# Two stacked blocks on one core: sublayer boundaries worked in halves, and wide products in one more feed-forward block

### Which function is being tuned?

```python
def first_block(x, c, ...):
    c_act = jax.nn.silu(c)
    for l in range(DEPTH):                       # DEPTH = 2
        mod = (c_act @ w_ada[l] + b_ada[l])[:, None, :]
        shift_a, scale_a, gate_a, shift_f, scale_f, gate_f = jnp.split(mod, 6, axis=-1)
        h = rmsnorm(x, g_mix_pre[l]) * (1.0 + scale_a) + shift_a
        y = hybrid_mixer(h, ...)
        x = x + gate_a * rmsnorm(y, g_mix_post[l])
        h = rmsnorm(x, g_ffn_pre[l]) * (1.0 + scale_f) + shift_f
        x = x + gate_f * rmsnorm(swiglu(h, w_gate_up[l], w_down[l]), g_ffn_post[l])
    return x

def swiglu(h, w_gate_up, w_down):                # 1024 -> 2 x 2816 -> 1024
    g, u = jnp.split(h @ w_gate_up, 2, axis=-1)
    return (jax.nn.silu(g) * u) @ w_down
```

### Which lines change?

F1 uses the wide products in the chunks "second" and c2 to c9 (`wide`), with the copies and additions that go with them. Its gate rows are summed after the last chunk, since their banks are now in use before. At the three modulated boundaries the squares and the residual are made in halves of 512 features, the half's square of a result starting when its half is multiplied; the first blocks of the second tile are shifted on VectorE and then copied and split, with no part on GpSimd; idle products fall from 6 and 5 to 3 and 1. Before F0, the rounding and the split of the first weights of F0 come behind the gate's weights and the first residual. In M1 one weight unit's split and one group's transposed rows move by a step. The diff, cut:

```diff
@@ -445,7 +446,7 @@
         def wide(p, tag):
 
 
-            return folded(p) and tag in ("second", "loop")
+            return folded(p) and tag in ("second", "loop") or p == "F1" and tag in ("second", *chunks_of(p))
 
         def unscaled(p):
 
...
@@ -751,6 +752,8 @@
                         s = slice(k * D + c * 512, k * D + c * 512 + 512)
                         mm = mm3(B[4 + 2 * t + c], lh[:, k, t, :], ll[:, k, t, :],
                                  alternating(hi[:, s]), alternating(lo[:, s]), first and k == 0, last and k == 1)
+                        if half and k == 1 and c == 0:
+                            mm.then_inc(tensor_step, st.step(half))
                 return mm
 
             def into_y_pair(p, names, parts, first, last, before):
...
@@ -765,7 +768,8 @@
                         end = last and t == 1 and i == 1
                         follower = next_of.get(p) if end and unscaled(next_of.get(p)) else None
                         halfway = (lambda: transposes(following[p], xn, 0)) if end and modulated(following.get(p)) else None
-                        mm = into_y_tile(t, *units[i], lh, ll, first and i == 0, last and i == 1, follower, halfway)
+                        half = f"{p}.y{t}.0" if last and i == 1 and modulated(following.get(p)) else None
+                        mm = into_y_tile(t, *units[i], lh, ll, first and i == 0, last and i == 1, follower, halfway, half)
                         if t:
                             mm.then_inc(unit_multiplied, st.step(names[i], unit_multiplied))
                     if last and t == 0:
...
@@ -836,14 +840,14 @@
                         pe.wait_ge(job_summed, st.at("M1.acc_scale"))
                         sum_columns("M1.cols_scale", acc_scale, B[banks[1]])
                     else:
-                        idle_products(6, spare)
+                        idle_products(3, spare)
                     second = by_tokens(unit(True), 1, banks, n)
                     split = st.units(st.r + RING, 0)
                     second(0, p, "rounded")
                     transposes(p, xn, 1)
                     pe.wait_ge(unit_split, split)
                     second(0, None, "rest")
-                    idle_products(5, spare)
+                    idle_products(1, spare)
                     if p == "M1":
                         pe.wait_ge(vector_step, st.at("M1.ada2"))
                     first(1, p).then_inc(unit_multiplied, st.step(names[0], unit_multiplied))
...
@@ -920,7 +924,7 @@
 
                 def body(tag, prev):
                     back = 1 if tag == "loop" else 0
-                    if folded(p):
+                    if folded(p) or p == "F1":
                         pe.wait_ge(vector_step, st.at(f"{p}.{prev}.gate_joined", back))
                     else:
                         pe.wait_ge(scalar_step, st.at(f"{p}.{prev}.silu", back))
...
@@ -930,7 +934,7 @@
                         stationary_wide(UP_BANKS, f"{p}.{tag}.up")
                     else:
                         stationary(B[0], f"{p}.{tag}.gate")
-                        pe.wait_ge(vector_step, st.at(f"{p}.{prev}.{'up_joined' if folded(p) else 'mul'}", back))
+                        pe.wait_ge(vector_step, st.at(f"{p}.{prev}.{'up_joined' if folded(p) or p == 'F1' else 'mul'}", back))
                         stationary(B[1], f"{p}.{tag}.up")
 
                 def down(tag, prev, back, first):
...
@@ -942,10 +946,11 @@
                         pe.wait_ge(vector_step, st.at(f"{p}.{(names[-1], 'last')[i]}.act"))
 
                 (first_pair_folded if folded(p) else first_pair)(p, (0, 1), (f"{p}.first.gate", f"{p}.first.up"))
-                if folded(p):
+                if wide(p, "second"):
                     def halfway():
                         pe.wait_ge(vector_step, st.at(f"{p}.first.mul"))
-                        spread_inverse(p, B[2])
+                        if folded(p):
+                            spread_inverse(p, B[2])
                     stationary_wide(GATE_BANKS, f"{p}.second.gate", halfway)
                 else:
                     stationary(B[3], f"{p}.second.gate")
...
@@ -974,6 +980,7 @@
                         body("loop", "loop")
                         down("loop", "loop", 1, False)
                 body("last", names[-1])
+                after("last")
 
                 into_y_pair(p, (f"{p}.last.down", f"{p}.end.down"), (act_parts, last_parts), False, True,
                             last_inputs)
...
@@ -1526,7 +1533,7 @@
 
             def gate_of_last(c):
 
-                if c == 6:
+                if c == "last":
                     pe.wait_ge(job_summed, st.at("F1.acc2"))
                     sum_rows("F1.rows2", acc[:, D:2 * D], (2, 3))
 
...
@@ -1605,25 +1612,37 @@
                     act.wait_ge(vector_step, st.at(f"{prev}1.1"))
                     square(f"{p}.sq1", 1, x[:, 1, :])
                     return
+                def result_squares(t):
+                    act.wait_ge(tensor_step, st.at(f"{post}.y{t}.0"))
+                    square(f"{post}.psq{t}.0", 4 + t, Yt[:, t, 0:512])
+                    act.wait_ge(st.sem_of(f"{post}.y{t}"), st.at(f"{post}.y{t}"))
+                    square(f"{post}.psq{t}.1", 6 + t, Yt[:, t, 512:D])
+
+                def residual_squares(t):
+                    for g in range(2):
+                        act.wait_ge(vector_step, st.at(f"{prev}{t}.{g}"))
+                        square(f"{p}.sq{t}.{g}", t + 2 * g, x[:, t, g * 512:g * 512 + 512])
+
                 if modulated(p):
-                    act.wait_ge(st.sem_of(f"{post}.y0"), st.at(f"{post}.y0"))
-                    square(f"{post}.psq0", 4, Yt[:, 0, :])
-                    act.wait_ge(vector_step, st.at(f"{prev}0"))
-                    square(f"{p}.sq0", 0, x[:, 0, :])
+                    result_squares(0)
+                    if p == "F0":
+                        hi_lead(post, lead)
+                    residual_squares(0)
                     wait_pair(p)
                     hi(lead)
                     act.wait_ge(vector_step, st.at({"F0": "M0.ada1", "M1": "M1.ada0", "F1": "M1.ada1"}[p]))
                     for g in (0, 1):
                         to_h_part(p, 0, g)
-                    act.wait_ge(st.sem_of(f"{post}.y1"), st.at(f"{post}.y1"))
-                    square(f"{post}.psq1", 5, Yt[:, 1, :])
+                    result_squares(1)
                     for g in (2, 3):
                         to_h_part(p, 0, g)
                     if p[0] == "F":
                         hi(lead)
-                    act.wait_ge(vector_step, st.at(f"{prev}1"))
-                    square(f"{p}.sq1", 1, x[:, 1, :])
-                    to_h(p, 1)
+                    residual_squares(1)
+                    act.wait_ge(vector_step, st.at(f"{p}.shifted"))
+                    copy(h_hi[:, 0:2, 1, :], shape3(tmp[:, 0:2 * P], 2)).then_inc(scalar_step, st.step(f"{p}.hh1.0"))
+                    for g in (1, 2, 3):
+                        to_h_part(p, 1, g)
                     return
                 for t in range(NT):
                     if post:
...
@@ -1685,9 +1704,9 @@
                         act.drain()
                         act.activation(junk[:, 0:1], ident[:, 0:1], ACT.Silu)
                     act.wait_ge(unit_multiplied, st.at(f"{p}.{tag}.{'gate' if before else 'up'}"))
-                    if folded(p) and before:
+                    if wide(p, tag):
                         move_low(p, tag, "gate", GATE_BANKS)
-                        act.wait_ge(vector_step, st.at(f"{p}.{tag}.scaled"))
+                        act.wait_ge(vector_step, st.at(f"{p}.{tag}.{'scaled' if folded(p) else 'gate_joined'}"))
                         act.activation(tmp[:, 0:2 * S], gate_scaled, ACT.Silu).then_inc(scalar_step, st.step(f"{p}.{tag}.silu"))
                     elif folded(p):
                         act.wait_ge(gpsimd_step, st.at(f"{p}.rs"))
...
@@ -1880,7 +1897,8 @@
                 hi_of("out1")
                 group_to_h("moba")
                 st.r = first + len(MIX_LOADS[l])
-                hi_lead(p, LEAD)
+                if l:
+                    hi_lead(p, LEAD)
 
             def hgrn(p):
                 f = lambda v: v.rearrange("p a b -> p (a b)")
...
@@ -2247,6 +2265,23 @@
                     dve.scalar_tensor_tensor(x[:, t, :], tmp[:, :], stat[:, 2, 4 + t:5 + t], x[:, t, :], ALU.mult, ALU.add)\
                         .then_inc(vector_step, st.step(f"{done}.x{t}"))
 
+                def post_norm_early(t):
+                    dve.wait_ge(st.sem_of(f"{done}.post"), st.at(f"{done}.post"))
+                    if t:
+                        dve.wait_ge(vector_step, st.at(f"{done}.x0"))
+                    for g in range(2):
+                        s = slice(g * 512, g * 512 + 512)
+                        dve.wait_ge(scalar_step, st.at(f"{done}.psq{t}.{g}"))
+                        dve.scalar_tensor_tensor(halves(tmp[:, s]), Yt[:, t, s].rearrange("p (n two) -> p two n", two=2),
```

(99 more changed lines are left out.)

1 line of the change is left out of this document (added).

### What does the profiler show before the change?

The page is one execution under the profiler, slowest core; times in us unless marked ns, Lnnn a source line. Parts: engine busy times, 40 slices in busy tenths (PEclk is TensorE's granted clock), DMA queues, the critical chain, the costliest instruction groups (busy, mean ns, idle before and its releaser), DMA issues.

```text
span 2499.3 us, 40327 instructions
## 1 busy us (share of the span) xinstructions
PE 2444.6 (98%) x15597; PEld 2238.2 (90%) x15597; DVE 1784.3 (71%) x2195; ACT 1392.8 (56%) x1964; POOL 238.9 (10%) x385
## 2 busy tenths in 40 slices
PE   6999999999999999999999899999999999999998
PEld 6889998899999998998999799999989989999897
DVE  6869966665666897667667766666676676689765
ACT  4754457544554766546555655555665465576653
POOL 5140011200100131000001000000010000022000
PEclk8999999999999999999999999999999999999999
DMA  9659953475566545566554366566566666554563
GB/s 366 212 202 396 360 170 125 139 266 193 197 210 202 173 156 198 201 201 204 200 193 161 119 239 201 187 213 202 189 205 201 202 203 200 193 163 163 192 200 133
DMA packets 345626, 508.21 MB, mean 203 GB/s; under 512 B 9798, under 2 KB 296605, under 8 KB 341405
## 3 DMA queue, kind: packets, MB, share of 16 engines
q1 hardware_dynamic: 340368, 494.11, 58.4%
q0 software_dynamic: 4320, 11.47, 1.3%
q10 hardware_dynamic: 812, 0.91, 0.1%
HBM read 504.62 MB, written 1.84 MB: 203 GB/s over the span
## 4 chain that ended last, share of the span: by engine, by line
PE 85%; DVE 6%; ACT 4%; issue 2%; DMA 2%; POOL 0%; DVEq 0%; SPq 0%; ACTq 0%
PE B L703 20%; PE B L704 10%; PE Y L664 9%; PE Y L666 9%; PE Y L665 9%; PE B L664 6%; PE B L665 6%; PE B L666 6%; ACT w_hi L1552 1%; DVE w_lo L2213 1%; DMA raw<-in_w_in 1%; DVE M L2223 1%; DMA M<-in_w_ada 1%; PE B L1072 1%; PE B L721 1%
## 5 line engine op out<-in xcount | busy, mean ns | idle before, releaser
L2213 DVE TENSOR_TENSOR w_lo<-raw,w_hi 128x2048 fp32r<-128x2048 f32 (+2 forms) x409 | 929.2, 2273 | 185.2 <-ACT w_hi L1552 185.1
L1552 ACT ACTIVATE w_hi<-raw 128x2048 fp32r<-128x2048 f32 (+2 forms) x413 | 779.7, 1891 | 349.6 <-PE B L704 211.4
L703 PE MATMUL B<-h_both,w_hi 128*128 128x512 f32 x2304 | 760.5, 382 | 0.0
L704 PE MATMUL B<-h_both,w_lo 128*128 128x256 f32 x2304 | 628.0, 273 | 0.0
L703 PEld LDWEIGHTS B<-h_both,w_hi 128*128 128x128 f32 x2304 | 435.5, 189 | 60.3
L704 PEld LDWEIGHTS B<-h_both,w_lo 128*128 128x128 f32 x2304 | 442.2, 192 | 1.9
L2223 DVE TENSOR_TENSOR xn<-B,xn 128x256 f32<-128x256 f32 (+1 forms) x296 | 114.2, 426 | 295.2 <-ACT xn L1583 290.4
L664 PE MATMUL B<-h_both,w_hi 128*128 128x256 f32 x1148 | 318.6, 278 | 1.1 <-DVE w_lo L2213 1.1
L666 PE MATMUL B<-h_both,w_lo 128*128 128x256 f32 x1148 | 315.7, 275 | 0.0
L665 PE MATMUL B<-h_both,w_hi 128*128 128x256 f32 x1148 | 315.7, 275 | 0.0
L664 PE MATMUL Y<-w_hi,a_hi 128*128 128x512 f32 x812 | 308.4, 380 | 0.0
(11 more groups left out here) (384 smaller groups left out, 3551.0 us busy)
## 6 DMA issues: line engine op xcount, KB each, us to landing
raw<-in_ffn_w_in SPq DMA_DIRECT2D x160, 1024.0 KB, 5.0
raw<-in_ffn_w_out SPq DMA_DIRECT2D x88, 1024.0 KB, 4.9
raw<-in_w_gate_up SPq DMA_DIRECT2D x40, 1024.0 KB, 6.7
M<-in_w_ada SPq DMA_DIRECT2D x37, 1024.0 KB, 8.9
raw<-in_hgrn_w_in SPq DMA_DIRECT2D x28, 1024.0 KB, 5.3
raw<-in_w_down SPq DMA_DIRECT2D x22, 1024.0 KB, 5.0
raw<-in_ffn_w_in SPq DMA_DIRECT2D x32, 512.0 KB, 4.8
raw<-in_diff_w_in SPq DMA_DIRECT2D x12, 1024.0 KB, 5.1
```

Source lines behind the costliest of these rows:

```text
L703: pe.matmul(B[banks[c]], hi[:, s], h_both[:, k].rearrange("p t a j -> p (a j) t"), start=k == 0, stop=False)
L704: mm = pe.matmul(B[banks[c]][:, 0:S], lo[:, s], tokens_of(h_hi[:, k]), start=False, stop=k == KD - 1)
L1552: act.activation(w_hi[st.n % RING][:, 0:n], raw[st.r % RING][:, 0:n], ACT.Copy).then_inc(unit_rounded, 1)
L2213: dve.tensor_tensor(w_lo[s][:, 0:n], raw[st.r % RING][:, 0:n], w_hi[s][:, 0:n].bitcast(F32), ALU.subtract).then_inc(unit_split, st.step("" ...
```

### What were the times without the change?

| | before |
|---|---|
| median of 3 runs | 2500.65 us (2499.51 to 2500.85) |
| the profiled execution: time, span | 2501.05 us, 2499.3 us |
| TensorE matmul busy | 2444.6 us (98%) |
| VectorE busy | 1784.3 us (71%) |
| ScalarE busy | 1392.8 us (56%) |
| GpSimd busy | 238.9 us (10%) |
| chain that ended last, TensorE's share | 85% |
| boundaries before F0, M1, F1 | about 145 to 171, 338 to 357 and 460 to 482 us |

### Faster or slower?

Run time stayed within half a per cent, up by 0.16%.

The changed kernel took 2505.56 us (median; 2503.51 to 2507.39), the kernel before 2500.64 us on the same chip: a ratio of 1.0016 with a 95% interval of 1.0009 to 1.0023. It is slower by 4 to 5 us (0.16% of 2500.64 us is 4.0 us, the medians differ by 4.9 us), where 9.7 us less were forecast; that lies in the band within 0.2%, to which the forecast gave a chance of 0.11. The profiled execution of the changed kernel took 2503.82 us.

The account below looks back on a forecast made before the run. TensorE was taken to bound the kernel, waiting at three boundaries of the first block for VectorE's normalised rows. Savings of 2.2 + 5 + 2.5, about 9.7 us, all on TensorE's path, gave 2491 us, range 2486 to 2496.

Parts of the forecast that it names:

- the band within 0.2%: Whole kernel: the outcome of a time within 0.2% of the kernel before, chance 0.11, beside faster 0.85 and slower 0.04.
- 2.2 us for the wide products: Second feed-forward block, 9 of 11 chunks: 288 pairs of wide products each save about 0.0076 us, 2.2 us in all.
- 5 us for the boundaries: Three boundaries of the first block: halves, shifted blocks off GpSimd and a later split save about 5 of 9.1 us waited.
- 2.5 us for idle products: Same three boundaries: 18 fewer idle products, at most 4.5 us, taken as 2.5 us where the data comes earlier.
- the 9.1 us of waits: TensorE's waits taken to lie at the boundaries: 5.5 us for xn and 3.6 us for the shifted blocks of h.
- The slower course that the forecast named: Second feed-forward block: extra moves and additions delay activation 1.5 us in 9 chunks, 13.5 against 7.5 us gained; 2507 us; slower 0.04.

### Why was the prediction wrong?

**The main cause is one weight unit moved by a head in the mixer M1.** The forecast left it out: its sum was 2.2 us for the wide products, 5 us for the boundaries and 2.5 us for idle products, with no term for M1's order, which was put at nothing without a reason. It cost 3.8 us by time and 3.27 us in the trace. The kernel before with that order alone took 2505.53 against 2501.73 us, ratio 1.0020 (1.0011 to 1.0029), and the changed kernel with the old order 2501.25 us, ratio 1.0000 (0.9991 to 1.0009); putting back the weight unit out2 alone gave 2500.85 us, ratio 1.0003 (0.9993 to 1.0012). The change moved out2's rounding on ScalarE (1.90 us) and its split on VectorE (2.29 us) ahead of a head's maxima and of the keys that TensorE's next scores need. VectorE works its instructions in order: it stood idle for 2.35 us until the rounding was done, then made the split, and only then the maxima and the keys. So the keys came 2.88 us later (425.75 against 422.87), in a kernel that was 0.37 us ahead until then, and TensorE waited 3.28 us where it had not waited. In the old place the same split had run beside TensorE's sums and scores.

That VectorE runs in order is what these traces show: the scores that the maxima read were made from 421.09 on, and the maxima still start at 425.20, just as the split ends (422.99 + 2.29 = 425.28). The Trainium skill, "TensorE: Matmul & The Clock Gate", in the table at its head, calls the queues of ScalarE, VectorE and GpSimd strictly first in, first out, and these starts agree with it.

**The wait went with a fall of the clock, which cost a second time.** After 3.28 us without work TensorE's granted clock was 0.73 of full speed over 426 to 431 us, against 1.00 in the kernel before: part of the stretch ran at 1.2 in place of 2.4 GHz. Both traces with this wait show the fall, and none of the six without it. The sums of the gate's rows that came next took 3.63 in place of 1.94 us, 1.69 us more. Against that, a wait of 1.44 us for the exponentials, which the split had caused at its old place, is gone. The sum, 3.28 + 1.69 - 1.44 = 3.53 us, is close to what the trace shows across the step, 3.27 us (from 0.37 us ahead of the kernel before to 2.90 us behind); the kernel before with M1's new order alone lost the same 3.27 us there. Its median puts it at 3.8 us. The traced executions of the changed kernel and of the one with M1's order alone are among the quickest of theirs; what the others lose beyond this is in no trace, though with M1's order alone the slowest execution had the lowest mean clock (2510.75 us at 0.991, against 2502.96 us at 0.996).

**The boundaries were sized from waits, not from the chain that ends them.** The forecast took 5 us of the 9.1 us of waits, and 2.5 us more for idle products; alone, the new boundaries with fewer idle products took 2501.53 against 2501.65 us, ratio 1.0000 (0.9991 to 1.0009). In the traces they gain 0.7 us in all: 0.7 us before F0, compared among executions whose clock stayed up there, then a loss of 0.6 us before M1, where TensorE now waits 0.74 us for a split of weights in place of 0.33 us, and a gain of 0.6 us before F1. The reading of the waits was off as well: of the 3.6 us for the shifted blocks 2.3 us lie in the first 60 us of the program, at no boundary.

The first tile of the boundary before F0 gained what halves can give: its wait for xn fell from 3.23 to 2.32 us (from 3.03 to 2.31 us with the wide products alone and with the boundaries alone, whose clock stayed up). On the second tile the gain was lost between the engines. There the result's scaling on VectorE starts 1.93 us earlier than before (159.34 against 161.27), but then VectorE waits 0.38 us for GpSimd's root, and the residual in two halves took 2.11 us, where the whole had taken 1.28 us. VectorE is then free to make the shifted blocks only 0.71 us earlier (163.13 against 163.84). These are lines of the changed kernel, the first one the residual of the first tile, and then of the kernel before:

```profile
149.90 1.41 DVE L2281 SCALAR_TENSOR_TENSOR x<-tmp,stat,x 128x512 f32<-128x512 f32 x2
...
159.34 1.38 DVE L2275 SCALAR_TENSOR_TENSOR tmp<-Y,post 128x512 f32<-128x512 f32 x2
...
161.01 1.65 POOL L3198 TENSOR_TENSOR xn<-h_both,col 128x256 f32<-128x256 f32 x2
161.10 2.11 DVE L2281 SCALAR_TENSOR_TENSOR x<-tmp,stat,x 128x512 f32<-128x512 f32 x2 [0.38 <-POOL stat L3178]
...
163.13 1.11 DVE L2373 SCALAR_TENSOR_TENSOR h_both<-Y,col,xn 128x128 fp32r<-128x128 f32 x4
...
163.88 0.45 PE L895 MATMUL B<-w_hi,h_both 128*128 128x512 f32 x1 [1.41 <-DVE h_both L2373]
```

```profile
161.27 1.29 DVE L2243 SCALAR_TENSOR_TENSOR tmp<-Y,post 128x512 f32<-128x512 f32 x2 [0.98 <-ACT junk L1589]
...
162.10 2.30 POOL L3132 TENSOR_TENSOR xn<-h_both,col 128x256 f32<-128x256 f32 x2
...
162.64 1.28 DVE L2247 SCALAR_TENSOR_TENSOR x<-tmp,stat,x 128x1024 f32<-128x1024 f32 x1
163.84 1.27 DVE L2320 SCALAR_TENSOR_TENSOR h_both<-Y,col,xn 128x128 fp32r<-128x128 f32 x4
```

The Trainium skill, "GPSIMD Engine Reference", section "Specifications", says that GpSimd shares its SBUF interfaces with VectorE and contends with VectorE's instructions that have two SBUF inputs. The residual is such an instruction, and the traces agree: the two halves took 1.41 us at the first tile, with no GpSimd instruction beside them, and 2.11 us here beside a subtraction. But the halves did not bring this in. In the kernel before the whole residual ran beside the same subtraction, and there GpSimd paid: 2.30 us, against 1.32 us for the two subtractions ahead of them. Where the clock had not fallen, the residual took 1.84 us in halves (the boundaries alone) and 1.63 us whole (the wide products alone), so halving it costs 0.21 us there; the 0.83 us between 2.11 and 1.28 us is of this pair of executions.

**The idle products gave nothing.** The forecast counted 2.5 us for 18 fewer of them, because the data behind them would come earlier. With these alone left out the kernel took 2502.44 against 2501.65 us, ratio 1.0002 (0.9993 to 1.0011). They filled a wait: before F0 those ahead of the second weights fell from 1.50 to 0.83 us, and the wait behind them grew from 0.6 to 1.3 us.

**The wide products were right in F1.** The forecast was 2.2 us, from two spacings of products. With F1's products alone made wide a chunk takes 15.66 in place of 15.90 us, 9 x 0.24 = 2.16 us, and F1 took 2.36 us less in the trace; by time, 2499.83 against 2501.73 us, ratio 0.9996 (0.9987 to 1.0005), the gain is not clear of the noise. In the changed kernel F1 gave 1.61 us: one chunk waited 0.49 us for a split:

```profile
509.67 0.45 PE L704 MATMUL B<-h_both,w_hi 128*128 128x512 f32 x1 [0.49 <-DVE w_lo L2231]
```

The slower course that the forecast named, activations late in each chunk of F1, did not happen. That its 2507 us lies near the measured 2505.56 us is chance.

**What the first block gained was lost again in the second.** In the changed kernel a weight of the mixer 0m landed late: ScalarE waited 1.70 us for it, against 0.89 us with the wide products alone, and TensorE then 0.8 us. From F1's end into 0m the changed kernel lost 1.00 us against the kernel before, and the two that had all of it but out2's new place or M1's new order lost 1.35 and 1.11 us. With the wide products alone the loss was 0.19 us and with the boundaries alone 0.12 us, so it takes both. Behind 0m these three kernels lost 0.6 to 0.8 us more, most of it at 2190 to 2240 us. By the traces that is why the changed kernel with the old order of M1 ended level with the kernel before and not about 2 us ahead. Why the weight lands late only with both parts stays open.

### What carries over to other kernels?

Price every line of a diff, a moved one too: here two instructions of about 2 us each, put ahead of the small ones that the bottleneck engine waits for, cost 3.3 us in the trace, more than the visible parts of the change brought (0.7 and 1.6 us). A wait can be cut only by what its whole chain gains; first see where in the run it lies, then follow the chain over all engines and look for instructions that share an engine or a port, rather than take a part of the wait. Idle products that filled a wait were free here; count them as part of it. A gain in one stage is not yet a gain at the end: follow it through the stages behind.

### What did the runs show of the hardware?

The clock did not fall in every execution of the same instructions. At the boundary before F0 TensorE stood idle for 3.23 us in the traced execution of the kernel before, and for 3.03 us in that with the wide products alone, whose instructions up to there are the same. The granted clock over 155 to 160 us (third number from the end), first before, then with the wide products:

```profile
155.00:160.00 5.00, 4.01 (x15) 3.60 (x16) 3.63 (x8) 2.80 (x5) 1.64 (x3) 0.66 0.00 0
```

```profile
155.00:160.00 5.00, 3.34 (x19) 2.76 (x20) 3.73 (x8) 4.34 (x9) 1.96 (x4) 1.00 0.00 0
```

The one at full clock was 0.36 us behind at 140 us and is 1.13 us ahead in F0, so the fall cost about 1.5 us. The length of the wait alone does not decide it. The changed kernel waited only 2.32 us there and its clock fell too (0.66), while three kernels with the same boundary and waits of 2.31 to 2.32 us stayed at 1.00. In M0, at 111 us, a wait of 1.11 us was followed by a fall with the boundaries alone, while one of 1.10 us was not in the kernel before, whose instructions are the same up to there. The stretch of 110 to 115 us, first with the boundaries alone, then before:

```profile
110.00:115.00 5.00, 3.94 (x17) 3.49 (x18) 4.10 (x9) 4.77 (x16) 0.00 (x0) 0.69 0.37 103
```

```profile
110.00:115.00 5.00, 3.83 (x28) 2.99 (x27) 4.90 (x12) 5.00 (x17) 0.00 (x0) 1.00 0.35 103
```

A difference of 1 us between single traces of these kernels can therefore not be put down to a change without a look at the clock.
